# Row sums by halves of the tokens, the gate weights' low part issued earlier, the first mean squares one step later

### What is the reference?

```python
u = rmsnorm(h, pre_norm_w)                      # mean square over d_model = 1024
lru_x, lru_gate, q, f_raw, v, hgrn_gate = split(u @ w_in)
xc = causal_depthwise_conv(lru_x, conv_w, conv_b)
y_lru = rg_lru(xc, w_a, b_a, w_x, b_x, lam) * silu(lru_gate)
o = hgrn2_chunked(silu(q), 1 - f, v, log(f))    # f = lb + (1 - lb) * sigmoid(f_raw)
o = rmsnorm(o, gnorm_w, per head of 128)        # the second mean squares
y_hgrn = o * silu(hgrn_gate)
h = h + rmsnorm(concat(y_lru, y_hgrn) @ w_out, post_norm_w)
```

### Which lines change?

There are three parts. First, the last addition to the row sums and the two operations that split the result (high part on ScalarE, low part on VectorE) are cut into two halves of 512 tokens each; `square_sums` waits for each half by itself, and the small `exp_operands` now follow the low parts instead of standing between the sums and them. Second, GpSimd issues `low("G", 0)`, the DMA that completes `gwl`, one place earlier, ahead of `high("q", 1)`. Third, `mean_squares(0)` stands behind step m = 3 of the output projection instead of m = 2.

```diff
                 high("G", 0)
                 high("X", 2)
                 high("q", 0)
+                low("G", 0)
                 high("q", 1)
-                low("G", 0)
                 lru_constants_begin()
...
                 high_fourth()
-                act.wait_ge(squares_added, KD - 1)
-                A(ssum_h[:], ssum[:], ACT.Copy).then_inc(squares_high, 1)
+                for half in range(2):
+                    t = slice(half * HALF, (half + 1) * HALF)
+                    act.wait_ge(squares_added, KD - 1 + half)
+                    A(ssum_h[:, t], ssum[:, t], ACT.Copy).then_inc(squares_high, 1)
...
-                    dve.wait_ge(squares_added, KD - 1)
+                    dve.wait_ge(squares_added, KD)
...
                 add_squares(KD - 2)
-                add_squares(KD - 1)
+                dve.wait_ge(x_squared, KD)
+                dve.wait_ge(squares_added, KD - 2)
+                for half in range(2):
+                    t = slice(half * HALF, (half + 1) * HALF)
+                    TT(ssum[:, t], ssum[:, t], sqs[(KD - 1) % 4][:, t], ALU.add).then_inc(squares_added, 1)
+                for half in range(2):
+                    t = slice(half * HALF, (half + 1) * HALF)
+                    dve.wait_ge(squares_high, half + 1)
+                    TT(ssum_l[:, t], ssum[:, t], ssum_h[:, t], ALU.subtract).then_inc(squares_low, 1)
                 exp_operands()
-                dve.wait_ge(squares_high, 1)
-                TT(ssum_l[:], ssum[:], ssum_h[:], ALU.subtract).then_inc(squares_low, 1)
                 low_fourth()
...
                 def square_sums():
                     pe.wait_ge(ones_rounded, 1)
-                    pe.wait_ge(squares_high, 1)
-                    pe.wait_ge(squares_low, 1)
                     for half in range(2):
                         t = slice(half * HALF, (half + 1) * HALF)
+                        pe.wait_ge(squares_high, half + 1)
+                        pe.wait_ge(squares_low, half + 1)
...
-                        if (m, n) == (2, 1):
+                        if (m, n) == (3, 1):
                             mean_squares(0)
```

### Where does the old version spend its time?

One profiled execution on the slowest core, in us unless ns is written; L12 is line 12 of the kernel. 1 busy time (PEld: TensorE's weight loads), 2 busy tenths in 40 slices (PEclk: granted clock), 3 DMA queues, 4 the chain that ended last, 5 costly groups with the idle time before them and its releaser, 6 DMA issues.

```text
span 408.3 us, 4717 instructions; the slowest of 8 cores (407.1 to 408.3 us)
## 1 busy us (share of the span) xinstructions
PE 400.0 (98%) x1918; PEld 334.7 (82%) x1918; DVE 237.2 (58%) x258; ACT 253.1 (62%) x246; POOL 58.9 (14%) x100
## 2 busy tenths in 40 slices
PE   8999999999999999999999999999999999999994
PEld 7887878888888888888888888888888888889883
DVE  3698985398696337546253242561433639488942
ACT  5895758586996288794185761970976307247631
POOL 1011981020121011000511201101110100000000
PEclk9999999999999999999999999999999999999999
DMA  8971959649449665454687996499497318635501
GB/s 199 322 256 59 213 94 208 154 66 288 158 67 217 181 154 118 140 103 90 220 153 219 244 208 214 122 218 258 130 205 193 66 39 273 226 121 167 143 0 51
DMA packets 11685, 66.94 MB, mean 164 GB/s; under 512 B 1680, under 2 KB 2192, under 8 KB 5392
## 3 DMA queue, kind: packets, MB, share of 16 engines
q0 software_dynamic: 7488, 50.33, 51.1%
q1 hardware_dynamic: 4032, 16.30, 13.0%
q10 hardware_dynamic: 144, 0.00, 0.0%
HBM read 66.11 MB, written 0.52 MB: 163 GB/s over the span
## 4 chain that ended last, share of the span: by engine, by line
PE 85%; DVE 5%; DMA 5%; issue 2%; ACT 1%; SPq 1%; DVEq 0%; POOL 0%
PE prod L1394 32%; PE prod L1406 21%; PE mix L1460 11%; PE mix L1406 8%; PE prod L1588 4%; DMA gwl<-gates 3%; DMA I<-xT 2%; DVE H L1091 2%; PE prod L1485 2%; PE mix L1485 2%; PE mix L1476 1%; PE mix L1498 1%; DVE WOl L1248 1%; PE prod L1346 1%; PE mix L1469 1%
## 5 line engine op out<-in xcount | busy, mean ns | idle before, releaser
L1394 PE MATMUL prod<-xh,hi 128*128 128x512 f32 x208 | 81.5, 392 | 0.0
L1394 PE MATMUL prod<-xh,lo 128*128 128x512 f32 x208 | 81.0, 390 | 0.0
L1394 PE MATMUL prod<-xl,hi 128*128 128x512 f32 x208 | 81.0, 389 | 0.0
L595 ACT ACTIVATE lo<-hi 128x2048 fp32r<-128x2048 f32 x22 | 41.4, 1904 | 20.8 <-DMA hi<-pairs 20.8
L1406 PE MATMUL prod<-hi,xh 128*128 128x512 f32 x128 | 50.5, 394 | 0.0
L1406 PE MATMUL prod<-lo,xh 128*128 128x512 f32 x128 | 49.9, 390 | 0.0
L1406 PE MATMUL prod<-hi,xl 128*128 128x512 f32 x128 | 49.8, 389 | 0.0
L1394 PEld LDWEIGHTS prod<-xh,lo 128*128 128x128 f32 x208 | 39.0, 188 | 8.2
L1394 PEld LDWEIGHTS prod<-xl,hi 128*128 128x128 f32 x208 | 39.1, 188 | 7.9
L1394 PEld LDWEIGHTS prod<-xh,hi 128*128 128x128 f32 x208 | 39.1, 188 | 7.9
L580 ACT ACT_TABLE_LOAD x27 | 34.6, 1283 | 1.7 <-PEq L1680 1.2
(11 more groups left out here) (246 smaller groups left out, 744.5 us busy)
## 6 DMA issues: line engine op xcount, KB each, us to landing
hi<-pairs POOLq DMA_DIRECT2D x22, 1024.0 KB, 7.2
lo<-pairs POOLq DMA_DIRECT2D x22, 1024.0 KB, 10.5
WO<-w_out SPq DMA_DIRECT2D x3, 2048.0 KB, 10.1
gwh<-gates POOLq DMA_DIRECT2D x4, 512.0 KB, 7.7
gwl<-gates POOLq DMA_DIRECT2D x4, 512.0 KB, 5.8
WO<-w_out SPq DMA_DIRECT2D x2, 1024.0 KB, 8.8
XC<-xT SPq DMA_DIRECT2D x3, 512.0 KB, 14.0
R<-xT SPq DMA_DIRECT2D x4, 256.0 KB, 5.7
```

The lines of the kernel that those rows point to most:

```text
L595: A(lo[i][:], hi[i][:], ACT.Copy, scale=-1.0).then_inc(minus_high, 1)
L1394: ins = M(product(g)[:, half * HALF:(half + 1) * HALF], w[:, i % 2, k], u[:, half, k], start=(first and k == 0), stop=(last and k == KD - 1))
```

### How fast was the old version?

| what | value |
| --- | --- |
| median of 3 runs | 410.62 us (410.51 to 410.64) |
| the profiled execution, its time | 410.03 us |
| the profiled execution, span of the slowest core (core 5) | 408.3 us |
| spans of cores 0 to 7 | 408.1, 407.2, 407.5, 407.3, 407.2, 408.3, 407.2, 407.1 us |
| TensorE matmul busy | 400.0 us, 98% of the span |
| ScalarE, VectorE, GpSimd busy | 253.1, 237.2, 58.9 us |
| TensorE's share of the chain that ended last | 85% |
| granted TensorE clock of the cores | 0.996 to 0.999 |

### What did the forecast say?

TensorE was taken to bound the kernel. Core 5 would win 0.7 + 0.4 + 0.3 = 1.4 us, but core 0 limits the gain to 0.5: 410.62 - 0.5 = 410.1 us; predicted 410.0, range 409.3 to 410.5.

### Did it help?

The kernel needs nearly the same time, 0.36% less.

The change made the kernel faster: 408.77 us as the median of 6 runs against 410.32 us, a ratio of 0.9964 with a 95% interval of 0.995 to 0.9978, or about 1.5 us. I had forecast 410.0 us and, as the likeliest outcome, no difference beyond 0.2%.

What follows compares the result with a forecast made beforehand.

Steps and rivals of the forecast that it cites:

- TensorE bounds the kernel: Whole kernel: TensorE is busy for 98% of the span, so only its few waits can be won.
- all three waits: TensorE on core 5: 0.7 us before the first gates, 0.4 before the row sums, 0.3 before the first mean squares; each goes.
- The low part was to land before TensorE asks: First gates: the gate weights' low part, issued about 2.5 us sooner, lands before TensorE arrives at roughly 51.1 us.
- The estimate for the row sums' low part: Row sums: the subtraction, ending at 35.2 us before, ends at 34.4 us, before the products in front are through.
- The new wait of about 1.5 us: Before the second slabs: pending weights or decay constants come later, giving 411.6 us; slower by over 0.2% had chance 0.05.
- core 5, whose three listed waits add up to 1.4 us: Slowest core before: losing 0.7 + 0.4 + 0.3 us takes its span from 408.3 to about 406.9 us.
- The step that failed: Core 0, at 408.1 us, wins only 0.3 us, ends near 407.8, so the slowest core gains 0.5 us, not 1.4.
- the mean squares' term: Before the first mean squares: TensorE's 0.3 us wait goes, as the operand is asked for 1.4 us later than before.

### Why was the prediction wrong?

**That TensorE bounds the kernel and only its waits can be won** held. Its share of the chain that ended last rose from 85% to 97%, and its busy time hardly moved (400.0 to 399.2 us).

**That all three waits go** held: the waits for the gate weights' low part, for the row sums and for the mean squares are gone from all eight cores. The low part was to land before TensorE asks: over the profiled executions of kernels that issue it late, it landed between 48.3 and 52.2 us, where the first gates start between 50.4 and 52.2; where it is issued early it landed between 44.4 and 48.4. It was forecast about 2.5 us sooner and came 4.2 us sooner on average (50.2 to 46.1 us). The estimate for the row sums' low part, 34.4 us, erred to the safe side too; it was whole at 33.9 us. The new wait of about 1.5 us that was named as the way to slower did not come: no list of TensorE's waits in the changed kernel has one.

**That core 5, whose three listed waits add up to 1.4 us, goes to 406.9 us** came true in part by luck. It ended at 406.9. But from start to start of its matmuls the three places had cost it 2.0 us (0.61, 0.96 and 0.43, worked out as for core 0 below), and in the execution after the change its last matmul before the row sums started 0.46 us later, at 35.05 us instead of 34.59. Without that delay it would, by this working, have ended near 406.4 us.

**The step that failed is the next one**: that core 0, at 408.1 us, had lost its time waiting 0.9 us for its own input, shows neither the wait for the gate weights nor that for the row sums, so could win only the 0.3 us of the mean squares, and would hold the slowest core near 407.8 us. The slowest core ended at 407.0. Three things were wrong in it.

*First, a wait that the list doesn't show was put at nothing.* On core 0 of the kernel before, TensorE's timeline around the row sums and around the first gates is

```profile
34.72 0.61 PE L1346 MATMUL mix<-xl,hi 128*128 128x512 f32 x2
35.45 0.47 PE L1334 MATMUL mix<-xch,ones_r 128*128 128x512 f32 x1
...
36.45 0.39 PE L1346 MATMUL prod<-xh,hi 128*128 128x512 f32 x1
...
51.18 0.39 PE L1394 MATMUL prod<-xh,lo 128*128 128x512 f32 x1
51.61 0.50 PE L1460 MATMUL mix<-xch,gwh 128*128 128x512 f32 x1
...
52.18 0.39 PE L1460 MATMUL mix<-xcl,gwh 128*128 128x512 f32 x1
```

The six steps from 34.72 to 36.45 us took 1.73 us; the same steps take 1.36 us on core 5 after the change (34.82 to 36.18), where nothing holds them up. So 0.37 us was lost. The three steps from 51.18 to 52.18 us took 1.00 us instead of 0.68, 0.32 lost. With the net 0.43 us of the mean squares (worked out below), core 0 had lost 1.1 us at the three places, not 0.3. That puts it near 407.0 us. What it waited for can be read as well. Its first row-sum matmul began 0.14 us after VectorE had finished the low part (35.31 us). The gate weights landed at 51.5 us, just before the first gate matmul at 51.61, and the waits of TensorE's weight loads on this core (us in total, times, longest) name them:

```profile
PEld mix L1460 <- DMA gwl<-gates: 0.9, 2, 0.5
```

The same working on all eight cores gives, as an estimate, a slowest core of 407.0 us; on a second traced execution of the kernel before it gives 407.1. The changed kernel's slowest core was measured at 407.00 us on average.

*Second, the wait for the input was made to carry all of core 0's lateness.* Core 0 ended 0.90 us behind the median core. When its last matmul before the row sums started (34.95 us), it was 0.34 us behind; 0.34 us came at the first gates, and 0.31 us at a later use of the gate weights, at 160.77 us, the second of the two waits in the line above, which the change doesn't aim at. In the same trace core 6 waited 0.5 us for its input and ended at 407.2 us.

*Third, the core that is last was taken as given, but it changes from one execution to the next.* Over 58 executions of the kernel before, each of the eight cores was the slowest in 4 to 12 of them. The time is the mean of a maximum over eight cores, so it also falls when rare long delays are taken off all of them.

A further 0.3 us of the distance between 410.1 and 408.77 us is the starting point: the median of three runs of the kernel before was 410.62 us, of six runs 410.32.

**The main cause, with its number.** At the three places together (the row sums, the first gates, the first mean squares) TensorE lost more time than its listed waits show, and on every core; the change gave it back. From start to start, over the 16 cores of two traced executions of the kernel before, it lost 0.34 us on average at the row sums, 0.14 us at the first gates and a net 0.43 us at the mean squares, 0.9 us together. The mean span of all cores fell by 0.81 us, from 407.42 to 406.61. The two early losses were uneven (1.57 us on core 5 of the profiled execution, 0.19 us on core 6), and so the slowest core gained more than the mean: its span fell by 1.40 us, from 408.40 to 407.00. Of that, before rounding to the last digit, 0.76 us is a fall of the median core (407.35 to 406.59), for which the prediction had 0.3, and 0.63 us a narrower spread above it (1.04 to 0.41 us).

By part, from runs with one part alone: the gate weights' transfer ahead of the next slot's took 0.46 us off the slowest core, 0.34 of it spread; the mean squares one step later 0.42 us, 0.30 of it common to the cores; the row sums by halves 0.33 us, about half of each. The split of each into two is no surer than 0.1 us. With the gate weights and the row sums together the slowest core lay 0.37 us above the median core, and in no execution was it 0.8 us or more above it, where in 38 of 58 it was before.

Where the uneven delays come from was looked at in single executions. The gate weights' own transfer took longer on some cores than on others. For the row sums, with the mean squares alone moved, one core waited 1.5 us because ScalarE had stood 2.39 us for a block of the input, and with the gate weights alone moved, one waited 0.7 us after ScalarE had stood 1.76 us for such a block. With the halves in place, none of 32 traced cores lists the wait for the row sums, against 9 of 32 without them.

The Trainium skill, "DMA: Bandwidth & Descriptors", section "Issuing engines are not separate DMA queues", says that transfers run on the same 16 DMA engines and interleave whichever engine started them. No run here varies the issuing engine; both transfers are GpSimd's. That they interleave fits the traces: with the next slot's high part queued ahead of it the low part took 10.46 us on average over 32 cores, and 9.20 us when issued in front of it. The larger gain was the earlier issue, about 3 us.

The Trainium skill, "Perfetto Trace Analysis", section "Optimizing Scalar/DVE Operations", advises that where these engines aren't saturated but make others wait, breaking up their instructions may let work be done sooner. The traces agree: VectorE is busy for 58% of the span, the halves cost it 0.06 us for each pair, and the chain of last links fell from 3.65 to 2.68 us.

**A smaller miss, in the mean squares' term.** It was put at the 0.3 us that the list of waits shows. From the first gate matmul to the end the traced cores took 356.29 us without that part (40 cores) and 355.88 us with it (24 cores), 0.41 us less. The wait cost more than its row: TensorE's starts around it, in the timeline of core 5 before:

```profile
383.13 0.40 PE L1588 MATMUL prod<-WOh,Hl 128*128 128x512 f32 x1
383.84 0.47 PE L1580 MATMUL mix<-o2h,ones_r 128*128 128x512 f32 x1 [0.31 <-DVE o2l L1290]
384.14 0.39 PE L1581 MATMUL mix<-o2l,ones_r 128*128 128x512 f32 x1
384.37 0.40 PE L1588 MATMUL prod<-WOh,Hh 128*128 128x512 f32 x1
```

The same view after, around the second mean squares:

```profile
385.22 0.40 PE L1596 MATMUL prod<-WOh,Hl 128*128 128x512 f32 x1
385.49 0.47 PE L1588 MATMUL mix<-o2h,ones_r 128*128 128x512 f32 x1
385.80 0.39 PE L1589 MATMUL mix<-o2l,ones_r 128*128 128x512 f32 x1
386.03 0.40 PE L1596 MATMUL prod<-WOh,Hh 128*128 128x512 f32 x1
```

Three steps at 0.23 us are 0.69 us; before, they took 384.37 - 383.13 = 1.24 us, 0.55 lost. After, the first mean squares lose nothing, but the second ones now come right behind their operand and take 386.03 - 385.22 = 0.81 us, 0.12 lost. The net is 0.43 us, beside the 0.41 measured.

What stays open is whether the two early parts help each other. Taken alone they gave 0.79 us together, as a pair 0.98 us, with standard errors of about 0.2 and 0.1 us. Open is also what makes the 0.41 us that the slowest core still lies above the median.

### What carries over to other kernels?

Where the time is that of the slowest of several cores, read the waits of every core over several executions before choosing which core limits: a wait that one core shows once can be the one that makes another core last in other executions, and to remove it can be worth more than its mean (the gate weights' wait cost 0.14 us on average over the cores, and its removal took 0.46 us off the slowest). Compare the spans' median and their maximum apart; they say whether a change helps all cores or trims the tail. And where a place matters, measure it on every core from start to start against the regular step, and read the waits of the weight loads beside those of the matmuls: a core whose matmuls list no wait there can still lose a few tenths of a microsecond.

### What did the runs show of the hardware?

- The transfer of 512 KB that completes the first gate weights took from 8.9 to 12.1 us to land, on different cores and in different executions, in the four traced executions that issue it late, and from 8.0 to 10.8 us in the four that issue it early.
- A wait of TensorE costs more than its listed idle time, since a matmul is recorded as 0.39 us long where the next one regularly starts 0.23 us after it: with that step, 0.31 us of idle time cost 0.55 us, and the 0.69 us before the first gates on core 5 cost 0.95 us (starts at 51.09, 52.16 and 52.50 us). The matmul behind the first one after a wait also starts late, 0.30 to 0.34 us after it instead of 0.23.
- So a short wait of the matmuls isn't listed at all: of 32 traced cores with the gate weights issued late, eight lost between 0.16 and 0.97 us at the first gates, and the lists name two.
